# A decoder step on one core: order of the first joint products, score groups in two column strips, split first weights, another last norm, 12 matmuls ahead of the first

## The chip, the cores and the metric

The kernel runs on one core of a Trainium2 chip. Its time is that of one execution on the device, in microseconds (us). Three runs of the kernel before gave a median of 1587.6 us (1587.02 to 1588.33).

## The reference

One inference step of a two-layer decoder with 512 prompt tokens and 64 sampled tokens (8 sequences of 8), width 1024, all in float32:

```python
h = rms_norm(x, g_mix_pre)
proj = h @ w_in                                # 1024 -> 3584, split into q, f, i, g | q, k, v
rec_out = hgrn2(...)                           # 4 heads: S_t = diag(f_t) S_{t-1} + k_t v_t^T; o_t = S_t^T q_t, in chunks
attn = dilated_attention(...)                  # 8 heads of 64, three (window, dilation) patterns mixed
x = x + rms_norm(concat(rec_out, attn) @ w_out, g_mix_post)
h = rms_norm(x, g_mlp_pre)
x = x + rms_norm(square(relu(h @ w_up)) @ w_down, g_mlp_post)   # 4096 hidden
```

Outputs are the new x, the recurrent states and the new keys and values.

## The kernel before

Activations lie transposed, features on the 128 partitions and tokens along the row. The 576 tokens are cut into half 0 (320: the 64 sampled and 256 prompt tokens) and half 1 (256). Each weight block is 128x1024 float32; it comes by DMA into a ring of four slots (`w_raw`). ACT copies it to a rounded part (`w_high`), DVE subtracts that from the block (`w_rest`), and PE multiplies three times: rest by high, high by rest, high by high, 24 matmuls for 8 chunks of the contraction (lines 1261 to 1282). The activations are split into the same two parts.

Every engine has its own list of work, written by hand: all walk through one list of outputs, and a table (`steps_at`) says which further step of the layer stands behind which output. Engines meet at semaphores. Within an engine all is done in the order of the list.

In the up and down projections of the MLP, quarters 2 and 3 take both halves of tokens together by a scheme with seven products instead of eight. The hidden values are mixed into T1 to T4 on DVE (`mix`), each is split into high and rest (`mix_rest`), and `pair` computes a pair of output blocks by seven products of 12 matmuls (0 to 6 of line 1331). A product takes half a weight block, an "entry"; four of the seven are sums of blocks, which POOL adds (`sums`, lines 867 to 876). Eight entries are held at a time; `half_rest` makes the rest part of an entry. A product's result is evicted by DVE in one to three instructions. Products 2, 5 and 6 go on in the bank of product 0, 3 and 4, and wait until that has been evicted (`j_ev`). There are four such stages (two layers, two quarters) of four pairs; the first pair of a stage follows the last up projection.

The recurrence's scores of a chunk of 128 tokens are built in levels, doubling the block from 1 to 128 tokens. PE makes one score group for four stages G, two head pairs g, two halves and two layers (`lev`, line 1370): 4 matmuls of 128x192. DVE copies the results under masks into the score tile (`fill`, line 1942). For half 0 and G below 2 two matmuls of 64 columns follow (line 1376) for the sampled tokens.

At the start, x's four parts come by DMA and are split unnormed into `first_high` (ACT, line 1169) and `first_rest` (DVE); block 0 is split by ACT and DVE, blocks 1 to 3 by ACT and POOL. At the end the last norm's squares are summed on DVE, then over the partitions on PE by a matrix of ones; ACT takes the root, DVE the reciprocal (line 1757), and DVE scales eight chunks (line 1772) and adds them to x (line 1776), which goes out by DMA in four parts.

Of the kernel before, what the change touches and what calls it, by code (L numbers as in the profile page):

```python
# [14 lines left out]
P = 128  # L15
# [31 lines left out]
GEMM_BANKS = 2  # L47
JB = ((4, 5, 6, 7), (0, 1, 2, 3))
# [215 lines left out]
def steps_of(at, o):  # L264
# [27 lines left out]
    if o.l == DEPTH - 1 and o.ph == "D1B" and o.i == KC - 1:  # L292
        here.append(("norm_sum", o.l, 3, 1))
        for p in range(4):
            here += [("post", o.l, 3, 1, p), ("y_part", o.l, p)]
# [91 lines left out]
def build(nc, xT, w, par, lbr, relb, s0, kcT, vc, cst_d, msk_d, rel_d, yT, sp_o, kT_o, v_o, ss_o, rel_row, rel_scr):  # L387
# [114 lines left out]
    def entry_source(p, i):  # L502
        if i in SUM_AT and p % HC:
# [14 lines left out]
           for i, two in enumerate(((o_hh[0] + 16 * WIDE[0], o_hl[0] + 16 * WIDE[0]), (o_va[1], part(1, 8))))]  # L518
# [4 lines left out]
            [place(f"bias1_{s}", [P, 2, 512], offset=o) for s, o in enumerate((o_vt[0], o_f))]]  # L523
    first_h = place("first_high", [P, KC, WIDE[0]], F32R, offset=part(0, 8))
# [19 lines left out]
             "u_sq", "u_set", "j_sum", "j_hi", "j_lo", "j_done", "j_ev", "t_raw", "t_hi", "t_lo", "x_hi", "x_lo", "f_mul", "w_lo_0", "dv", "st_out", "k_out", "v_out", "y_out"]  # L544
# [9 lines left out]
    lo_of = {v: ("w_lo_p", v) if v else ("w_lo_0", 1) for v in range(RING)}  # L554
# [61 lines left out]
    with nc.Block() as block:  # L616
        @block.sync
        def _(sp):
# [139 lines left out]
            def y_part(l, p):  # L758
                k = 4 * l + 3
                sp.wait_ge(S["x_even"], 4 * k + p + 1)  # L760
                sp.wait_ge(S["x_odd"], 4 * k + p + 1)
# [17 lines left out]
        def _(pool):  # L779
# [98 lines left out]
            for v in range(1, RING):  # L878
                rest(v)
# [9 lines left out]
        def _(act):  # L889
# [118 lines left out]
            def after(o):  # L1008
# [26 lines left out]
                elif o.kind == "D" and o.tile == Q_ORDER[o.h][-1]:  # L1035
                    act.wait_ge(S["ev_d"], o.evn)
                    square(norm_no(o.l, 3, o.h), o.k, acc[o.h][:, o.k, :], n)

# [126 lines left out]
            def x_high(p):  # L1165
                gain = prm[:, 0, 0:KC]
                act.wait_ge(S[f"x_part{p}"], 16)
                for c in (2 * p, 2 * p + 1):
                    A.activation(first_h[:, c, :], x[:, c, 0:WIDE[0]], ACT.Copy, scale=gain[:, c:c + 1]).then_inc(S["x_hi"], 1)
# [81 lines left out]
        def _(pe):  # L1251
# [7 lines left out]
            def gemm(o):  # L1259
                h, n, bank = o.h, WIDE[o.h], bank_of(o)  # L1260
                for v in o.loads:
                    name, value = lo_of[v]
                    pe.wait_ge(S[name], value)
# [17 lines left out]
            def normed(o, c):  # L1281
                if o.n == 0:
                    pe.wait_ge(S["x_lo"], c + 1)
                    return
# [56 lines left out]
            def norm_sum(l, k, h):  # L1341
                m = norm_no(l, k, h)
                pe.wait_ge(S["ssq"], 7 * m + 7)
# [12 lines left out]
            def lev(l, h, G, g):  # L1356
# [10 lines left out]
                for i in range(2):  # L1367
                    for c in range(2):
                        t0 = (PRO[h] + c * P) // 2
                        last = pe.matmul(ps[:, 3 + i, 256 * c:256 * c + 192].rearrange("p (z t) -> p z t", z=3),  # L1370
                                         kb[h][:, 2 * g + i, pro(h, c)], qx[h][g][:, i, :, t0:t0 + 64], start=True, stop=True)
# [245 lines left out]

            def first_sum(l):
# [14 lines left out]
        def _(dve):  # L1633
# [23 lines left out]
            def mix(o):  # L1657
# [16 lines left out]
                V.tensor_tensor(t_whole(T3, c), three, four, ALU.subtract).then_inc(S["t_raw"], 1)  # L1674
# [5 lines left out]
            def pair(o, before, late):  # L1680
# [14 lines left out]
                for i in range(PRODUCTS):  # L1695
# [30 lines left out]
                    if g + ENTRIES < PRODUCTS * HC:  # L1726
                        half_rest(p + (i + ENTRIES) // PRODUCTS, (i + ENTRIES) % PRODUCTS)
# [31 lines left out]
            def post(l, k, h, p):  # L1759
# [14 lines left out]
                for c in (2 * p, 2 * p + 1):  # L1774
                    dve.wait_ge(S["nap"], scaled_before(m) + c + 1)
                    V.tensor_tensor(x[:, c, cols], x[:, c, cols], acc[h][:, c, :], ALU.add)\  # L1776
                        .then_inc(S["x_odd" if c % 2 else "x_even"], 1)

# [60 lines left out]
            def after(o):  # L1839
# [31 lines left out]
                elif o.kind == "O" or (o.kind == "D" and o.tile == Q_ORDER[o.h][-1]):  # L1871
# [3 lines left out]
                    if o.k == KC - 1:  # L1875
# [56 lines left out]
            def lev(l, h, G, g):  # L1932
# [8 lines left out]
                def fill(z, mask, s):  # L1941
                    ins = V.copy_predicated(out=right(to, s),
                                            mask=masks[:, mask, :].rearrange("p (n s) -> p n s", s=s).unsqueeze(1)
                                            .broadcast_to([P, 4, 64 // s, s]),
                                            data=got[:, :, 64 * z:64 * z + 64].rearrange("p m (n s) -> p m n s", s=s))
# [19 lines left out]
                if G == 0:  # L1965
                    if h and g == 0:
                        dve.wait_ge(S["s_out1"], 32 * l + 32)
                    ins = V.tensor_tensor(to.rearrange("p m (t two) -> p m two t", two=2),
                                          got[:, :, 0:P].rearrange("p m (two t) -> p m two t", two=2),
                                          ident.rearrange("p (t two) -> p two t", two=2).unsqueeze(1).broadcast_to([P, 4, 2, 64]),  # L1970
                                          ALU.mult)
                    own(ins)
# [164 lines left out]
            x_low(0)  # L2137
            x_low(1)
            dve.wait_ge(S["w_hi"], 1)
            V.tensor_tensor(wlo[:, 0], raw[:, 0], whi[:, 0].bitcast(F32), ALU.subtract).then_inc(S["w_lo_0"], 1)  # L2140
# [108 lines left out]
```

## Time and profile before

| | before |
|---|---|
| median of three runs | 1587.6 us |
| profiled execution | 1587.26 us, of which the span 1585.5 us |
| PE busy | 1519.8 us (96%) |
| DVE busy | 1119.0 us (71%) |
| ACT busy | 823.8 us (52%) |
| POOL busy | 218.2 us (14%) |

A share of busy time says how much an engine does, not whether it is waited for: that is in the views of waits, of the timeline and of the chain that ended last. PE's matmuls overlap in the records, so the distance of their starts tells their pace, and their duration doesn't. A float32 matmul stands there as two passes.

### The profile page before, as it was taken

How to read it: one execution, taken by the hardware profiler on the slowest of the kernel's cores; microseconds unless marked ns; L12 is line 12 of the kernel's file. 1: busy time of each engine (PE TensorE's matmuls, PEld its weight loads, DVE VectorE, ACT ScalarE, POOL GpSimd, SP SyncE). 2: the span in 40 equal slices, each digit the busy share in tenths (PEclk: the TensorE clock that was granted, in tenths of full speed). 3: DMA queues.
4: the chain of work that ended last, by engine and by line, in shares of the span. 5: the costliest groups of instructions: out<-in, count | busy, mean ns of one | idle time of the engine just before them, and what ended most of it. 6: DMA issues, size and time to landing. Idle time of an engine off the chain costs nothing.

```text
span 1585.5 us, 30113 instructions
## 1 busy us (share of the span) xinstructions
PE 1519.8 (96%) x11792; PEld 1445.1 (91%) x11792; DVE 1119.0 (71%) x2032; ACT 823.8 (52%) x1581; POOL 218.2 (14%) x224
## 2 busy tenths in 40 slices
PE   6999999999999899899999999999999998998996
PEld 6998789998999899899999987899889998998996
DVE  6884768755576777777778556878555877678765
ACT  7446654565454434446664565546645543344552
POOL 2220123000000231310003100420010013114000
PEclk9999999999999999999999999999999999999998
DMA  6644744453543122236543466345435412312562
GB/s 216 201 153 163 269 158 147 147 167 95 160 146 107 54 81 81 81 121 190 173 153 123 164 237 232 107 134 176 137 106 161 147 54 80 119 38 84 164 217 79
DMA packets 76328, 222.74 MB, mean 140 GB/s; under 512 B 7923, under 2 KB 25715, under 8 KB 76060
## 3 DMA queue, kind: packets, MB, share of 16 engines
q1 hardware_dynamic: 76188, 220.81, 42.7%
q8 instruction: 95, 1.56, 0.4%
q14 instruction: 45, 0.37, 0.1%
HBM read 208.97 MB, written 14.44 MB: 141 GB/s over the span
## 4 chain that ended last, share of the span: by engine, by line
PE 82%; DVE 9%; ACT 4%; issue 2%; DMA 1%; SPq 1%; DVEq 0%; ACTq 0%
PE ps L1277 54%; PE ps L1331 11%; PE ps L1274 7%; PE ps L1370 3%; DVE w_rest L1639 2%; PE ps L1520 1%; PE ps L1535 1%; PE ps L1507 1%; DMA kc<-kcT 1%; ACT w_high L894 1%; DVE w_rest L1646 1%; DVE reg L1772 1%; DVE norm_every L1757 1%; DVE x L1776 1%; DVE s_in L2022 1%
## 5 line engine op out<-in xcount | busy, mean ns | idle before, releaser
L1277 PE MATMUL ps<-h_high,w_rest 128*128 128x320 f32 (+1 forms) x1888 | 568.4, 301 | 3.8 <-DVE w_rest L1639 2.4
L1277 PE MATMUL ps<-h_rest,w_high 128*128 128x320 f32 (+1 forms) x1888 | 558.1, 296 | 0.0
L1277 PE MATMUL ps<-h_high,w_high 128*128 128x320 f32 (+1 forms) x1888 | 558.1, 296 | 0.0
L1639 DVE TENSOR_TENSOR w_rest<-w_raw,w_high 128x1024 fp32r<-128x1024 f32 x300 | 373.0, 1251 | 40.3 <-ACT w_high L894 40.0
L1277 PEld LDWEIGHTS ps<-h_high,w_rest 128*128 128x128 f32 x1888 | 358.0, 190 | 19.4 <-issue 12.2
L894 ACT ACTIVATE w_high<-w_raw 128x1024 fp32r<-128x1024 f32 x304 | 317.1, 1051 | 112.5 <-PE ps L1277 76.4
L1277 PEld LDWEIGHTS ps<-h_rest,w_high 128*128 128x128 f32 x1888 | 358.2, 190 | 0.5
L1277 PEld LDWEIGHTS ps<-h_high,w_high 128*128 128x128 f32 x1888 | 358.1, 190 | 0.0
L1277 PE MATMUL ps<-u_high,w_rest 128*128 128x320 f32 (+1 forms) x512 | 153.4, 300 | 0.0
L1277 PE MATMUL ps<-u_high,w_high 128*128 128x320 f32 (+1 forms) x512 | 151.5, 296 | 0.0
L1277 PE MATMUL ps<-u_rest,w_high 128*128 128x320 f32 (+1 forms) x512 | 151.5, 296 | 0.0
L1331 PE MATMUL ps<-u_high,w_rest 128*128 128x320 f32 (+1 forms) x256 | 80.7, 315 | 23.5 <-issue 23.5
L1277 PEld LDWEIGHTS ps<-u_high,w_rest 128*128 128x128 f32 x512 | 97.2, 190 | 4.2 <-issue 3.9
L1274 PE MATMUL ps<-w_rest,h_high 128*128 128x256 f32 (+1 forms) x320 | 93.7, 293 | 4.3 <-DVE w_rest L1639 4.3
L1277 PEld LDWEIGHTS ps<-u_rest,w_high 128*128 128x128 f32 x512 | 97.2, 190 | 0.1
L1277 PEld LDWEIGHTS ps<-u_high,w_high 128*128 128x128 f32 x512 | 97.2, 190 | 0.0
L1274 PE MATMUL ps<-w_high,h_rest 128*128 128x256 f32 (+1 forms) x320 | 90.0, 281 | 0.0
L1274 PE MATMUL ps<-w_high,h_high 128*128 128x256 f32 (+1 forms) x320 | 90.0, 281 | 0.0
L1824 DVE SCALAR_TENSOR_TENSOR tmp<-ps,probs_s 128x320 f32<-128x320 f32 x64 | 31.2, 488 | 80.5 <-PE ps L1277 80.5
L1331 PE MATMUL ps<-u_rest,w_high 128*128 128x320 f32 (+1 forms) x256 | 79.8, 312 | 0.0
L1331 PE MATMUL ps<-u_high,w_high 128*128 128x320 f32 (+1 forms) x256 | 79.6, 311 | 0.0
L1331 PEld LDWEIGHTS ps<-u_high,w_rest 128*128 128x128 f32 x256 | 52.6, 205 | 24.5 <-issue 24.5
(252 smaller groups left out, 2646.7 us busy)
## 6 DMA issues: line engine op xcount, KB each, us to landing
w_raw<-w SPq DMA_DIRECT2D x336, 512.0 KB, 3.6
kc<-kcT SPq DMA_DIRECT2D x16, 512.0 KB, 8.3
vc<-vc SPq DMA_DIRECT2D x16, 512.0 KB, 7.4
s_in<-s SPq DMA_DIRECT2D x8, 512.0 KB, 6.1
ss<-s_in SPq DMA_DIRECT2D x8, 512.0 KB, 6.0
bias<-rel_scratch SPq DMA_DIRECT2D x8, 512.0 KB, 5.5
rel_scratch<-rel_row SPq DMA_DIRECT2D x1, 2560.0 KB, 12.7
bias<-rel_scratch SPq DMA_DIRECT2D x8, 256.0 KB, 4.9
```

Source lines behind the costliest of these rows:

```text
L894: A.activation(whi[:, v % RING], raw[:, v % RING], ACT.Copy).then_inc(S["w_hi"], 1)
L1274: last = pe.matmul(ps[0:rows, bank, 0:256].rearrange("p (s n) -> p s n", s=2), xt[:, c, t0:t0 + rows], wt[:, slot:slot + 2, c, :], **flags)
L1277: last = pe.matmul(ps[:, bank, 0:n], wt[:, slot, c, :], xt[:, c, :], **flags)
L1331: last = pe.matmul(ps[:, bank, at_cols], wt, xt, start=(begins and c == 0 and m == 0), stop=(c == HC - 1 and m == 2), skip_group_check=True)
L1370: last = pe.matmul(ps[:, 3 + i, 256 * c:256 * c + 192].rearrange("p (z t) -> p z t", z=3), kb[h][:, 2 * g + i, pro(h, c)], qx[h][g][:, i, ...
L1507: last = pe.matmul(ps[:, 5 + s, b0 * P:(b0 + nb) * P], qa[h][r, j, pro(h, u % 2)], src[r, j, c0:c0 + nb * P], start=True, stop=True)
L1520: last = pe.transpose(dst, prob[h][:, s, j * P:j * P + P], ident)
L1535: last = pe.matmul(ps[DH * s:DH * s + DH, bank, c0:c0 + P], va[j // 2][:, j % 2, a * DH:a * DH + DH], pt[h][:, s, j * P:j * P + P], start= ...
L1639: V.tensor_tensor(wlo[:, v % RING], raw[:, v % RING], whi[:, v % RING].bitcast(F32), ALU.subtract).then_inc(S["w_lo_d"], 1)
L1646: V.tensor_tensor(half_block(wlo, e), entry_source(p, i), half_block(whi, e).bitcast(F32), ALU.subtract)\
L1757: V.reciprocal(to, to).then_inc(S["n_inv"], 1)
L1824: V.scalar_tensor_tensor(tmp[:, gate_slot[o.n], 0:n], src, 0.0, every_u[:, 0:n], ALU.max, ALU.mult)\
```

## The change

In the first pair of a joint stage, DVE evicts the first product's first part ahead of the four splits, which with the last T3 and the entries from 6 on are put between the evictions. In the first three of the four stages of the recurrence's levels, the score matmuls are made for 64 tokens at a time, in two column strips of the array, and the fills follow in two halves. At the start the gains (`par`) are loaded first and x's first part ahead of block 0, which is split in quarters between x's chunks; block 1's rest moves from POOL to DVE, and PE runs 12 matmuls of ones. At the end ACT scales the last chunks by their gain, PE adds the eighth square itself, and DVE does four multiplications and four additions.

DVE's list at the first pair of a stage, before (`t_rest` and `u_rest` the splits, `w_rest` the entries, `reg` and `ps` the evictions):

```order
L1655 TENSOR_TENSOR t_rest<-t_raw,t_high 128x256
L1655 TENSOR_TENSOR u_rest_109<-t_raw,u_high_107 128x256
L1655 TENSOR_TENSOR t_rest<-t_raw,t_high 128x256 x2
L1646 TENSOR_TENSOR w_rest<-w_raw,w_high 128x512 x2
L1701 TENSOR_TENSOR reg_55<-reg_55,ps 128x320
L1703 COPY reg_61<-ps 128x256
L1704 TENSOR_SCALAR reg_61<-ps 128x256
L1646 TENSOR_TENSOR w_rest<-w_raw,w_high 128x512
L1710 TENSOR_TENSOR reg_55<-reg_55,ps 128x320
```

DVE's list at the same place now:

```order
L1735 TENSOR_TENSOR reg_55<-reg_55,ps 128x320
L1688 TENSOR_TENSOR t_rest<-t_raw,t_high 128x256
L1739 COPY reg_61<-ps 128x256
L1740 TENSOR_SCALAR reg_61<-ps 128x256
L1711 TENSOR_TENSOR t_raw<-u_b_120,u_b_121 128x256
L1688 TENSOR_TENSOR u_rest_109<-t_raw,u_high_107 128x256
L1688 TENSOR_TENSOR t_rest<-t_raw,t_high 128x256 x2
L1749 TENSOR_TENSOR reg_55<-reg_55,ps 128x320
L1679 TENSOR_TENSOR w_rest<-w_raw,w_high 128x512
L1751 TENSOR_TENSOR reg_55<-reg_55,ps 128x320
L1679 TENSOR_TENSOR w_rest<-w_raw,w_high 128x512 x2
L1754 TENSOR_TENSOR reg_61<-reg_61,ps 128x256
```

The first eviction has moved up past all four splits and two entries, and the entries stand behind later evictions.

PE's list at a score group of half 0, before:

```order
L1277 MATMUL ps<-h_rest_54,w_high 128x320
L1277 MATMUL ps<-h_high_53,w_high 128x320
L1370 MATMUL ps<-q_mov_133,reg_55 128x192 x4
L1376 MATMUL ps<-q_mov_133,reg_55 64x96 x2
L1277 MATMUL ps<-h_high_53,w_rest 128x320
```

PE's list at the same group now:

```order
L1290 MATMUL ps<-h_rest_54,w_high 128x320
L1290 MATMUL ps<-h_high_53,w_high 128x320
L1398 MATMUL ps<-q_mov_133,reg_55 64x96 x8
L1405 MATMUL ps<-q_mov_133,reg_55 64x96 x2
L1290 MATMUL ps<-h_high_53,w_rest 128x320
```

Four matmuls of 128 columns have become eight of 64, the same shape as the two that follow.

```diff
+FIRST_RESTS = ((), (6,), (7, 8), (9,), (10, 11), (12,), (13, 14))
...
             def pair(o, before):
                 if o.k == 0:
-                    mix_rest(o.l, o.tile, HC - 1, range(4))
-                    for v in late:
-                        rest_or_halves(v)
...
                     if i == 0:
                         V.tensor_tensor(a2, a2, whole, ALU.subtract).then_inc(S["j_ev"], 1)
+                        if o.k == 0:
+                            mix_rest(o.l, o.tile, HC - 1, (T4,))
...
                             V.tensor_tensor(b2, b2, prompt, ALU.subtract).then_inc(S["j_ev"], 1)
+                        if o.k == 0:
+                            mix_last(HC - 1)
+                            mix_rest(o.l, o.tile, HC - 1, (T1, T2, T3))
...
-                    if g + ENTRIES < PRODUCTS * HC:
-                        half_rest(p + (i + ENTRIES) // PRODUCTS, (i + ENTRIES) % PRODUCTS)
+                    for e in FIRST_RESTS[i] if o.k == 0 else (g + ENTRIES,):
+                        if e < PRODUCTS * HC:
+                            half_rest(p - o.k + e // PRODUCTS, e % PRODUCTS)
...
             def lev(l, h, G, g):      # PE; G == GROUPS - 1 stays as it was
+                        for b in range(0, P, 64):
+                            t1 = (t0 + b) // 2
+                            last = pe.matmul(ps[b:b + 64, 3 + i, 256 * c:256 * c + 96].rearrange("p (z t) -> p z t", z=3),
+                                             kb[h][:, 2 * g + i, t0 + b:t0 + b + 64], qx[h][g][:, i, :, t1:t1 + 32],
+                                             start=True, stop=True)
...
                 def fill(z, mask, s):  # DVE
+                        for b in (0, 64):
+                            r = slice(b, b + 64)
+                            ins = V.copy_predicated(out=right(to[r, :, r], s), mask=..., data=...)
...
                 if G == 0:
+                    own(V.memset(to[64:P, :, 0:64], 0.0))
+                    for r in (slice(0, 64), slice(64, P)):
+                        own(V.tensor_tensor(to[r, :, r]..., got[r, :, 0:64]..., ident[r, r]..., ALU.mult))
...
-            load(0)
+            sp.dma_start(prm[:], par).then_inc(S["p_in"], 16)
             for c in range(0, KC, 2):
                 sp.dma_start(x[:, c:c + 2, 0:WIDE[0]], xT[:, c:c + 2, 0:WIDE[0]]).then_inc(S[f"x_part{c // 2}"], 16)
                 if c == 0:
-                    sp.dma_start(prm[:], par).then_inc(S["p_in"], 16)
+                    load(0)
...
+            A.activation(rn[:, 1:2], eps[:], ACT.Copy)
             act.wait_ge(S["p_in"], 16)
             x_high(0)
-            high(0)
-            for p in range(1, 4):
-                x_high(p)
+            act.wait_ge(S["w_in0"], 16)
+            for p in range(4):
+                high_part(p)
+                x_high(2 * p + 1)
+                if p < 3:
+                    x_high(2 * p + 2)
...
+            pe.wait_ge(S["one_set"], 1)
+            for _ in range(12):
+                pe.matmul(ps[:, 6, 0:P], ones[:], ones[:], start=True, stop=True)
...
             def norm_sum(l, k, h):    # PE
+                if (l, k, h) == (DEPTH - 1, 3, 1):
+                    pe.matmul(ps[:, 7, 0:WIDE[h]], ones[:], ssq[:, 0:WIDE[h]], start=True, stop=False)
+                    pe.matmul(ps[:, 7, 0:WIDE[h]], ones[:], sqs[:, 1, 0:WIDE[h]], start=False, stop=True).then_inc(S["n_ms"], 1)
...
+            def last(l, p):           # DVE, two chunks of 256 at a time
+                V.tensor_tensor(last_t[:, two, :], last_g[:, two, :], every[:, 0:WIDE[1]]..., ALU.mult).then_inc(S["last_d"], 1)
+                V.tensor_tensor(x[:, two, cols], x[:, two, cols], last_t[:, two, :], ALU.add).then_inc(S["last_d"], 1)
```

## Rows read from the trace of the kernel before

**Rows 1.** PE's waits over the span: total us, times, longest us.

```profile
PE ps L1331 <- issue: 23.5, 4, 5.9
```

**Rows 2.** Timeline of PE at one stop: start us, us, line, instruction, idle before.

```profile
543.38 0.32 PE L1331 MATMUL ps<-t_rest,w_high 128*128 128x320 f32 x1
543.53 0.31 PE L1331 MATMUL ps<-t_high,w_high 128*128 128x320 f32 x1
549.69 0.61 PE L1331 MATMUL ps<-u_high,w_rest 128*128 128x320 f32 x1 [5.85 <-issue]
550.10 0.47 PE L1331 MATMUL ps<-u_rest,w_high 128*128 128x320 f32 x1
550.36 0.47 PE L1331 MATMUL ps<-u_high,w_high 128*128 128x320 f32 x1
```

**Rows 3.** Timeline of DVE round the same stop.

```profile
542.02 0.42 DVE L1674 TENSOR_TENSOR t_raw<-u_b,u_b 128x256 f32<-128x256 f32 x1
...
543.32 1.86 DVE L1655 TENSOR_TENSOR t_rest<-t_raw,t_high 128x256 fp32r<-128x256 f32 x2
545.11 3.42 DVE L1646 TENSOR_TENSOR w_rest<-w_raw,w_high 128x512 fp32r<-128x512 f32 x2
548.45 0.47 DVE L1701 TENSOR_TENSOR reg<-reg,ps 128x320 f32<-128x320 f32 x1
```

**Rows 4.** Timeline of POOL round the same stop, first and last of four.

```profile
543.48 1.42 POOL L867 TENSOR_TENSOR w_sums<-w_raw 128x512 f32<-128x512 f32 x1 [18.35 <-DMA w_raw<-w]
...
547.94 1.71 POOL L876 TENSOR_TENSOR w_raw<-w_raw 128x512 f32<-128x512 f32 x1
```

**Rows 5.** Groups of DVE by shape: busy us, mean ns of one, idle before.

```profile
L1942 DVE COPY_PREDICATED sc<-masks,ps 128x256 f32<-128x256 uint8 x80 | 39.9, 498 | 14.4 <-PE ps L1370 11.6 <-PE ps L1376 1.8
...
L1646 DVE TENSOR_TENSOR w_rest<-w_sums,w_high 128x512 fp32r<-128x512 f32 x36 | 24.9, 692 | 7.0 <-ACT w_high L904 7.0
...
L1948 DVE COPY_PREDICATED scs<-masks,ps 64x64 f32<-64x64 uint8 x16 | 4.4, 273 | 0.2
```

**Rows 6.** Stretches: length, busy of PE, PEld, DVE, ACT, POOL; granted clock; DMA.

```profile
302.00:304.00 2.00, 0.86 (x7) 0.89 (x8) 1.90 (x4) 0.19 (x1) 0.00 (x0) 1.00 0.10 41
548.00:556.00 8.00, 6.31 (x29) 6.34 (x30) 4.78 (x10) 1.04 (x2) 1.65 (x1) 0.57 0.33 129
1574.00:1576.00 2.00, 0.52 (x2) 0.12 (x2) 0.94 (x1) 0.47 (x1) 0.00 (x0) 0.93 0.00 0
```

**Rows 7.** Timeline of PE at two score groups and the GEMMs behind them.

```profile
81.69 1.46 PE L1370 MATMUL ps<-q_mov,reg 128*128 128x192 f32 x8
...
83.55 0.42 PE L1277 MATMUL ps<-h_high,w_rest 128*128 128x320 f32 x1
...
90.69 1.46 PE L1370 MATMUL ps<-q_mov,reg 128*128 128x192 f32 x8
91.86 0.44 PE L1277 MATMUL ps<-h_high,w_rest 128*128 128x320 f32 x1
```

**Rows 8.** Timeline of PE at attention passes in two strips.

```profile
1122.73 0.31 PE L1277 MATMUL ps<-h_high,w_high 128*128 128x320 f32 x1
1122.97 1.09 PE L1535 MATMUL ps<-prob_t,va_tok 128*64 128x128 f32 x16
1123.99 0.87 PE L1520 MATMUL ps<-cst,prob 128*128 128x128 f32 x6
```

**Rows 9.** Timeline of ACT at the start.

```profile
5.71 1.28 ACT L1169 ACT_TABLE_LOAD   x1 [5.71 <-DMA prm<-par]
...
11.59 1.04 ACT L894 ACTIVATE w_high<-w_raw 128x1024 fp32r<-128x1024 f32 x1
```

**Rows 10.** The chain that ended last, its end: start us, us, what.

```profile
1573.34 0.44 DVE square_sum L1746
...
1576.85 0.88 DVE reg L1772 x2
...
1582.12 0.33 DVE x L1776
```

More of the change, by code:

```diff
@@ L294, in steps_of @@
         for p in range(4):
-            here += [("post", o.l, 3, 1, p), ("y_part", o.l, p)]
+            here += [("last", o.l, p), ("y_part", o.l, p)]
     return here
@@ L523, in build @@
             [place(f"bias1_{s}", [P, 2, 512], offset=o) for s, o in enumerate((o_vt[0], o_f))]]
+    last_g = place("last_gained", [P, KC, WIDE[1]], offset=part(0, 8))
+    last_t = place("last_scaled", [P, KC, WIDE[1]], offset=part(0, 16))
     first_h = place("first_high", [P, KC, WIDE[0]], F32R, offset=part(0, 8))
@@ L553, in build @@
     block_of = {o.evn: o.loads[0] for o in outs if o.kind == "J"}
-    lo_of = {v: ("w_lo_p", v) if v else ("w_lo_0", 1) for v in range(RING)}
+    lo_of = {0: ("w_lo_0", 4), 1: ("w_lo_1", 1), **{v: ("w_lo_p", v - 1) for v in range(2, RING)}}
     for n, v in enumerate(single[RING:]):
@@ L876, in sums @@
                         V.tensor_tensor(s3, s3, a11, ALU.add).then_inc(S["j_sum"], 1)
-            for v in range(1, RING):
+            for v in range(2, RING):
                 rest(v)
@@ L1037, in after @@
                     square(norm_no(o.l, 3, o.h), o.k, acc[o.h][:, o.k, :], n)
+                    if o.h and o.l == DEPTH - 1:
+                        A.activation(last_g[:, o.k, :], acc[1][:, o.k, :], ACT.Copy, scale=prm[:, o.l, 3 * KC + o.k:3 * KC + o.k + 1])\
+                            .then_inc(S["gained"], 1)
             def q_odd(l, h, G, g):
@@ L1342, in norm_sum @@
                 m = norm_no(l, k, h)
+                if (l, k, h) == (DEPTH - 1, 3, 1):
+                    pe.wait_ge(S["ssq"], 7 * m + 6)
+                    take(7)
+                    pe.matmul(ps[:, 7, 0:WIDE[h]], ones[:], ssq[:, 0:WIDE[h]], start=True, stop=False)
+                    pe.wait_ge(S["sq"], 8 * m + 8)
+                    pe.matmul(ps[:, 7, 0:WIDE[h]], ones[:], sqs[:, 1, 0:WIDE[h]], start=False, stop=True).then_inc(S["n_ms"], 1)
+                    return
                 pe.wait_ge(S["ssq"], 7 * m + 7)
@@ L1673, in mix, with mix_last @@
                 V.tensor_tensor(t_whole(T4, c), two, t_whole(T2, c), ALU.subtract).then_inc(S["t_raw"], 1)
-                V.tensor_tensor(t_whole(T3, c), three, four, ALU.subtract).then_inc(S["t_raw"], 1)
+                if c < HC - 1:
+                    mix_last(c)
+            def mix_last(c):
+                V.tensor_tensor(t_whole(T3, c), ub[0][:, c % 2, :], ub[1][:, c % 2, :], ALU.subtract).then_inc(S["t_raw"], 1)
             def pair_squares(o):
@@ L1678, in pair_squares, with pair @@
                     add_square(norm_no(o.l, 3, 0), k, WIDE[0])
-            def pair(o, before, late):
+            def pair(o, before):
                 p, first = o.evn, PRODUCTS * HC * (o.evn // HC)
@@ L1874, in after @@
                         add_square(m, o.k - 1, n)
-                    if o.k == KC - 1:
+                    if o.k == KC - 1 and not (o.kind == "D" and o.h and o.l == DEPTH - 1):
                         add_square(m, o.k, n)
@@ L1967, in lev @@
                         dve.wait_ge(S["s_out1"], 32 * l + 32)
[L1968 to L1972, printed above, removed]
+                    own(V.memset(to[64:P, :, 0:64], 0.0))
+                    for r in (slice(0, 64), slice(64, P)):
+                        own(V.tensor_tensor(to[r, :, r].rearrange("p m (t two) -> p m two t", two=2),
+                                            got[r, :, 0:64].rearrange("p m (two t) -> p m two t", two=2),
+                                            ident[r, r].rearrange("p (t two) -> p two t", two=2).unsqueeze(1)
+                                            .broadcast_to([64, 4, 2, 32]), ALU.mult))
                     if with_own:
@@ L2160, in _ @@
             rest(RING + 2)
-            table = {"x_sq": x_sq, "norm_sum": norm_sum, "post": post, "pre": pre, "rel": rel, "q_odd": q_odd, "q_rise": q_rise,
+            table = {"last": last, "x_sq": x_sq, "norm_sum": norm_sum, "post": post, "pre": pre, "rel": rel, "q_odd": q_odd, "q_rise": q_rise,
                      "lev": lev, "upd": upd,
@@ L2166, in rest_or_halves @@
             def rest_or_halves(v):
+                if v in pair_of and v % RING == RING - 1:
+                    return
                 if v in pair_of:
@@ L2175, in _ @@
                 if o.kind == "J":
-                    pair(o, before, late)
+                    pair(o, before)
                     before = o
```

70 lines of the change are left out of this document (48 added, 22 removed).

## The prediction

> **What bounds the kernel now.** The page's busy shares come first: the matmul engine PE is busy 96% of the span, VectorE (DVE) 71%, ScalarE (ACT) 52%. So time is won where PE stands still, or where its instructions get cheaper. The view of PE's waits says where it stands still [rows 1]: after the start, most of all in four stops of up to 5.9 us, 23.5 us together, ahead of line 1331. Next I read the timeline of PE round one of the four stops [rows 2]: the second product of the first pair ends at 543.53 + 0.31 = 543.84, the third starts at 549.69. The stop is given to "issue", which names no releaser, so the code must: the third product accumulates into the bank of the first and waits for the three evictions of the first on DVE. The timeline of DVE shows why they are late [rows 3]: ahead of them stand four splits of the mixed activations (T4, T1, T2, T3) and two half blocks of weights. The last two splits take 1.86 us and the two halves 3.42 us, and the first eviction starts at 548.45, though PE was through with its product before the second one's end at 543.84.
>
> The halves are slow because of what runs beside them: POOL adds weight blocks from 543.48 to 549.65 [rows 4]. A half of 128x512 has a mean of 0.69 us in the group that reads sums [rows 5], and here 1.7 us.
>
> The stop costs more than itself. At 1.2 GHz the matmul starts are 0.26 us apart (550.10, 550.36), before it 0.15 (543.38, 543.53) [rows 2]. The granted clock from 548 to 556 has a mean of 0.57 [rows 6], so 6.9 of these 8 us were at 1.2 GHz instead of 2.4, some 5.5 of them after PE resumed at 549.69. That is 21 matmuls by 0.115 us, 2.4 us lost. One stop so costs 5.85 + 2.4 = 8.25 us, the four 33.
>
> **Part 1, the order in the first pair.** No work is added or dropped. DVE now evicts the first part of the first product as soon as it is done, then splits T4, evicts the other two parts, forms the last T3, splits T1, T2, T3, and puts the halves 6, 7, 8 between the later evictions. In the times of [rows 3]: the slot of T3 at 542.02 goes to the first eviction (0.47), the split of T4 (which waits for ACT) keeps its place behind it, two evictions of 0.4 follow, and the third product may start at 543.8. The 5.85 us stop goes. What is late next is found by going on in the list. T3 is formed at 543.66 and releases POOL at 544.1, so POOL's four additions again fall on what comes after. T1's split is through at 544.3. T2's and T3's, and the halves 6 and 7, meet POOL. [rows 3, 4] show the pattern: each of the slow DVE instructions ends just after one POOL addition ended. With some 1.4 us for each turn: T2's split 545.8, T3's 547.2, an eviction 547.6, half 6 at 549.2, an eviction 549.7, half 7 at 550.9, half 8 (POOL over) 551.5, and the eviction of the fourth product at 552.0. The sixth product waits for just that one; PE would be ready for it at 548.5, 543.8 plus three products of 12 matmuls by 0.147 us (256/320 of it where only 256 columns move). So a new stop of 3.5 us stands behind the old one. Bounds of it: nothing if POOL did not slow DVE (three splits of 0.42, three evictions of 0.4 and three halves of 0.69 are 4.5 us from 544.0 on, so 548.5), 5.8 us if all of POOL's 6.2 us came on top.
>
> The Trainium skill, "SBUF — State Buffer", section "Who interferes with whom", says that a VectorE instruction with two SBUF inputs and a GpSimd instruction that reads SBUF cannot run at once, and that the later one waits for the whole of the other, while one with at most one SBUF input is not touched. The trace agrees: 1.7 us instead of 0.69 [rows 3, 5]; the evictions, which read PSUM, keep their 0.47 us beside POOL. By a rule of shared speed without a lock, the new stop would be nearer nothing; that is the first rival.
>
> Does the new stop lower the clock? From 302 to 304 PE is busy for 0.86 of 2 us, and the granted clock stays 1.00 [rows 6]. In the stop of 5.85 us it fell after 548 (6.9 us of the 8 from there on are slow), over 4 us into it. Against this, it falls again between 1574 and 1576 (0.93 [rows 6]), when PE has had no more than the last sum of squares to do since 1573.3 at the latest [rows 10]. So 3.5 us lies between a stop that keeps the clock and ones that lose it; bounds 0 and 2.4 us for each, and I take the middle, 1.1. Gain of part 1: 4 x (8.25 - 0.1 - 3.5 - 1.1) = 14.2 us.
>
> **Part 2, scores in two column strips.** There are 32 score groups; 24 (the first three levels) change. A group was 4 float32 matmuls of 128x192, two passes each, 8 passes in 1.17 us (90.69 to 91.86, where the GEMM goes on); eight of the groups have 4 passes of 64 columns behind them, 1.86 us in all (81.69 to 83.55) [rows 7]. It becomes 8 matmuls of 64 output columns and 96 moving ones, 16 passes. The price of strips is in the trace: the attention's 16 passes of 128x64 with 128 moving columns take 1122.97 to 1123.99, 1.02 us, 0.13 for a pair of passes, less than one 192-column pass has of 1.17/8 = 0.15, and the switch at their end is in it [rows 8]; so two strips run side by side. With a quarter of the columns less: 1.02 less 8 x 0.026 is 0.82 us, and 0.09 for the switch at the start (1122.73 to 1122.97, less 0.147). A group alone gains 1.17 - 0.91 = 0.26; one with a 64-column group behind it, which now needs no switch, 1.86 - (0.91 + 4 x 0.08) = 0.63. 16 x 0.26 + 8 x 0.63 = 9.2 us. Bound: strips one behind the other, 16 x 0.08 + 0.2 = 1.5 us a group, which loses 0.33 on sixteen and gains nothing on eight, 5 us lost.
>
> On DVE 56 fills are cut in two. A fill of 256 elements has a mean of 0.50 us, one of 64 elements 0.27 [rows 5]; by the line through both, half a fill is 0.35 and the pair 0.70, 0.2 more at most. Some of a mean is overlap with the next start, so I take 0.13: 56 x 0.13 = 7 us. Eight memsets of 256 elements and eight split multiplications, by the same rows 0.4 us for both together, bring it to 10.4 us more DVE work. It lies beside GEMMs, and DVE is free for 29% of the span. What is queued behind a fill is the rise of the queries, for which the next group waits. I charge 1.2 us; bounds 0 and the whole 10.4. Net gain 8.0.
>
> The Trainium skill, "TensorEngine Tiling (Array Packing)", section "PSUM Bottleneck", speaks against this part: packing makes the matmuls faster and not the emptying of PSUM, which can become the bound. By it the 10.4 us of DVE would come out on top and the part would lose about 1 us; that is the third rival.
>
> **Part 3, the start.** The gains load goes first and ACT's table is loaded while it flies; before, ACT began after 5.71 + 1.28 = 7.0 and got through the eight splits of x and the weight blocks 0 and 1 at 11.59 + 1.04 = 12.6 [rows 9]. The gains, x's first part and block 0 are the same bytes that stood ahead of the gains' landing, so block 0 lands at about 5.7. The eight splits of x and the two blocks took 12.6 - 7.0 = 5.6 us; one split (some 0.5) now lies ahead of block 0's landing, and quarters cost some 0.4 more than a whole: 5.7 + 5.5 = 11.2, and 0.2 for hand-overs. The rest of block 1 moves from POOL to DVE. After this the chain of squares, root and rests on ACT and DVE is as long as before, so what it gains is the shift, 1.2 us (bounds: 0 if x's last part lands later than now, 2.4 if the chain finds DVE freer). PE itself may start its first GEMM at 6.5, and the 12 matmuls on ones, which run before any input is there, may raise its clock for it; but its third GEMM still waits for that chain, so both are priced at nothing beyond the 1.2.
>
> **Part 4, the tail.** The last addition of squares (0.44 [rows 10], and a hand-over of 0.05) goes, since PE sums the eighth square itself. Eight scalings and eight additions stood from 1576.85 to 1582.12 + 0.33 [rows 10], 5.6 us; now there are four of each with 512 elements, at 0.69 us [rows 5] less some overlap, 5.3. ACT's scaling of the last chunk lies beside the sum on PE. Gain 0.5 + 0.3 = 0.8, and 0.1 for ACT's part (bounds: 0.2 if each waits for the end of the one before, 1.6 at full overlap).
>
> **Sum**, against the profiled execution's 1587.3 us (its span and 1.8 us round it; the median is 1587.6): 1587.3 - 14.2 - 8.0 - 1.2 - 0.9 = 1563.0.
>
> **Rivals.** (1) POOL does not hold the DVE up, the new stop is near nothing: 4 x 4.6 = 18.4 less, 1544.6. For it: POOL may start later; against it: the slow halves of [rows 3]. Chance 0.16. (2) The stop moves whole: the sixth product waits as long as the third did and the clock falls as well; part 1 gives nothing, 1577.2. For it: the halves still stand ahead of an eviction; against: only half 6, 7 and 8 do. 0.06. (3) DVE's added 10.4 us come out on PE, part 2 loses 1.2: 1572.2; against it, the 29% of DVE that are free. 0.10. (4) The strips run one behind the other: 1563.0 + 8 + 5 + 1.2 = 1577.2; against it [rows 8]. 0.05. (5) Slower than before: the strips also pay the switch of 0.09 us from strip to strip, and for both passes of a matmul; 16 x (0.08 + 0.09) = 2.7 us a group, 1.55 more than now, 24 x 1.55 = 37; 1563.0 + 8 + 37 = 1608. The case is slower from the point where a group costs 0.7 us more than now, since the other parts give 16.3. In [rows 8] no such switch stands between strips. 0.03. The forecast itself: 0.60.
>
> **How the numbers follow.** The forecast's own range, from the clock at the new stop (4.4 either way) and part 2's charge, is 1555 to 1570. To leave out no more than a fifth I go down to half of rival 1 and up past rival 3: 1546 to 1573. A measurement of this kernel tells 0.2%, 3.2 us, from no change. Slower 0.03 (rival 5), same 0.02 (rivals 2 and 4 at their worst), faster 0.95.
>
> **What would show it.** PE's waits would have no stop of 5.9 us at the third product, and four of 3 to 4 us at the sixth, ended by DVE; the granted clock there tells whether it fell. The score groups would show 64x96 passes in pairs, 0.9 us a group. The first GEMM would start at about 6.5. I would be wrong if the sixth product doesn't wait, if a strip group takes over 1.2 us, or if new waits of PE on DVE appear between 50 and 280 us.

## The result: 10 us of the 24 forecast

| | time, us | ratio to before |
|---|---|---|
| before | 1587.3 (1584.8 to 1588.3, 4 runs) | |
| forecast | 1563.0 (1546 to 1573) | |
| after | 1577.7 (1574.2 to 1579.7, 4 runs) | 0.9937, interval 0.9921 to 0.9953 |

The change is faster, but the time lies above the range. The profiled execution of after took 1576.5, its span is 1574.7 (before 1585.5), so 10.8 us are to be found in the traces. To place them I set PE's instructions of the two kernels side by side in their order and read how much earlier each starts in after. The growth of that lead over a stretch is what the stretch gained:

| stretch (times of before) | forecast | seen in after |
|---|---|---|
| start, to 46 us | 1.2 | 1.3 |
| scores: 46 to 119, 217 to 320, 815 to 892, 990 to 1060 | 8.0 | 0.4 + 0.1 + 2.2 - 1.1 = 1.6 |
| first two pairs of the four quarters | 14.2 | 2.7 + 2.0 + 1.6 + 1.9 = 8.2 |
| tail | 0.9 | 0.7 |
| attention between them (waits for keys from a DMA) | 0 | -1.0 |

So two terms failed, the scores by 6.4 and the first pairs by 6.0; start and tail came as forecast.

PE's waits in after (us in total, times, longest), to be held against [rows 1]:

```profile
PE ps L1345 <- DVE w_rest L1679: 12.0, 4, 3.0
...
PE ps L1398 <- issue: 3.1, 8, 0.7
PE ps L1643 <- DVE att_sq L2190: 2.9, 2, 1.5
...
PE ps L1345 <- DVE reg L1740: 2.8, 2, 2.0
...
PE ps L1345 <- DVE reg L1743: 2.1, 2, 1.2
...
PE ps L1392 <- DVE sc L2000: 1.6, 2, 0.9
PE ps L1398 <- DVE q_mov L1963: 1.5, 2, 0.8
...
PE ps L1398 <- DVE scs L2008: 0.9, 2, 0.7
...
PE ps L1360 <- DVE square_sum L1786: 0.8, 1, 0.8
```

The four stops of 5.9 us are now four of 3.0 (line 1345 is 1331 of before). Four waits for evictions (lines 1740, 1743), 4.9 us together, are new. The tail's wait for the last squares is 0.8; before it was 1.42. Ahead of the score groups (lines 1398 and 1392) PE waits 7.1 us in all, and 2.9 for att_sq. Before had 2.4 and 0.9 in the same places:

```profile
PE ps L1370 <- issue: 2.4, 7, 0.5
...
PE ps L1614 <- DVE att_sq L2129: 0.9, 2, 0.4
```

The timeline of PE at the first of the four [rows 2], and at the new wait in the second pair:

```profile
548.84 0.28 PE L1345 MATMUL ps<-t_high,w_high 128*128 128x256 f32 x1
552.12 0.55 PE L1345 MATMUL ps<-u_high,w_rest 128*128 128x256 f32 x1 [3.00 <-DVE w_rest L1679]
552.47 0.42 PE L1345 MATMUL ps<-u_rest,w_high 128*128 128x256 f32 x1
552.69 0.41 PE L1345 MATMUL ps<-u_high,w_high 128*128 128x256 f32 x1
...
561.20 0.39 PE L1345 MATMUL ps<-u_high,w_rest 128*128 128x320 f32 x1 [0.86 <-DVE reg L1740]
```

VectorE (DVE) round the same stop [rows 3]:

```profile
544.37 0.42 DVE L1688 TENSOR_TENSOR u_rest<-t_raw,u_high 128x256 fp32r<-128x256 f32 x1
544.71 3.00 DVE L1688 TENSOR_TENSOR t_rest<-t_raw,t_high 128x256 fp32r<-128x256 f32 x2
547.63 0.47 DVE L1749 TENSOR_TENSOR reg<-reg,ps 128x320 f32<-128x320 f32 x1
548.02 1.39 DVE L1679 TENSOR_TENSOR w_rest<-w_raw,w_high 128x512 fp32r<-128x512 f32 x1
549.34 0.47 DVE L1751 TENSOR_TENSOR reg<-reg,ps 128x320 f32<-128x320 f32 x1
549.74 1.96 DVE L1679 TENSOR_TENSOR w_rest<-w_raw,w_high 128x512 fp32r<-128x512 f32 x2
551.61 0.41 DVE L1754 TENSOR_TENSOR reg<-reg,ps 128x256 f32<-128x256 f32 x1
...
557.60 2.40 DVE L1679 TENSOR_TENSOR w_rest<-w_raw,w_high 128x512 fp32r<-128x512 f32 x2
...
560.64 0.41 DVE L1740 TENSOR_SCALAR reg<-ps 128x256 f32<-128x256 f32 x1
```

POOL [rows 4], first and last of four additions, and the first of the next four:

```profile
544.63 1.34 POOL L868 TENSOR_TENSOR w_sums<-w_raw 128x512 f32<-128x512 f32 x1 [19.10 <-DVE t_raw L1711]
...
548.81 1.73 POOL L877 TENSOR_TENSOR w_raw<-w_raw 128x512 f32<-128x512 f32 x1
...
556.25 1.30 POOL L868 TENSOR_TENSOR w_sums<-w_raw 128x512 f32<-128x512 f32 x1 [5.72 <-DVE w_rest L1679]
```

The list was forecast to reach the fourth product's eviction at 552.0, and that one (line 1754) ends at 551.61 + 0.41 = 552.02; the view names the half before it, which had ended at 551.70. PE was ready at 549.12, not at 548.5, so the stop is 3.0 and not 3.5. What I didn't follow is the list behind it: POOL's next four additions begin at 556.25, two halves (557.60) take 2.40 us under them ahead of the second pair's first eviction, and PE waits again at 561.20.

The stretches of after (length, busy of PE, PEld, DVE, ACT, POOL, granted clock, DMA) [rows 6]:

```profile
551.57:554.99 3.42, 2.87 (x13) 2.90 (x14) 2.59 (x6) 0.00 (x0) 0.00 (x0) 0.50 0.64 261
...
1015.80:1019.20 3.40, 3.40 (x26) 3.18 (x26) 3.40 (x4) 1.42 (x4) 1.25 (x1) 0.50 0.69 164
```

The clock is at 1.2 GHz (0.50) behind each of the four stops; PE works through 2.9, 3.4, 3.1 and 3.4 us of the low stretches, and loses half, 6.4 us. It is at 1.2 GHz behind the wait for att_sq too (1.47 us at 1013.2), and from 19.1 to 25.9 at the start.

The scores: a group that doesn't wait, and one of the full-width groups that does [rows 7]:

```profile
1032.40 0.31 PE L1290 MATMUL ps<-h_high,w_high 128*128 128x320 f32 x1
1032.64 0.88 PE L1398 MATMUL ps<-q_mov,reg 128*64 128x96 f32 x16
1033.45 0.41 PE L1290 MATMUL ps<-h_high,w_rest 128*128 128x320 f32 x1
...
876.29 1.54 PE L1392 MATMUL ps<-q_mov,reg 128*128 128x192 f32 x8 [0.72 <-DVE sc L2000]
```

From 1032.40 to 1033.45 are 1.05 us, less the 0.147 of the GEMM's last matmul 0.90: the forecast had 0.91. With the 64-column group behind it a group takes 1.23, as forecast. So the strips have the price worked out, and the gain is lost in waits, such as the 0.72 here for DVE's fill: 4.7 us more of them ahead of the score groups and 2.0 more for att_sq, and 1.7 for the low clock behind one of the latter. That is 8.4 us, about the 7.6 by which the scores stay below the strips' 9.2. DVE's fills by shape (busy us, mean ns) [rows 5]:

```profile
L2000 DVE COPY_PREDICATED sc<-masks,ps 64x128 f32<-64x128 uint8 x112 | 37.9, 338 | 3.4
...
L1993 DVE COPY_PREDICATED sc<-masks,ps 128x256 f32<-128x256 uint8 x24 | 10.7, 447 | 4.4 <-PE ps L1392 4.1
```

The 24 fills that stayed whole are shorter than the mean of before (0.45 us against 0.50), so the other 56 took 39.9 - 10.7 = 29.2 us before, 0.52 each. Cut in two they take 37.9: 8.7 us more DVE work (7 forecast). With the clearings (2.2) and the cut multiplications (6.8, before 5.5) it is 12.2 (10.4 forecast).

### The profile page after: what moved, and what is told of

It reads as the page before. It is cut to its first block, busy times and chain, and to the rows that moved or that the text cites. A ratio compares the mean times of both kernels' runs of the same rounds, so it can differ in the third digit from the quotient of the medians.

```text
span 1574.7 us, 30630 instructions
## 1 busy us (share of the span) xinstructions
PE 1516.3 (96%) x12010; PEld 1434.1 (91%) x12010; DVE 1137.8 (72%) x2099; ACT 828.1 (53%) x1593; POOL 221.3 (14%) x223
## 4 chain that ended last, share of the span: by engine, by line
PE 73%; DVE 16%; issue 4%; ACT 4%; DMA 3%; SPq 1%; DVEq 0%; ACTq 0%
PE ps L1290 49%; PE ps L1345 9%; PE ps L1287 5%; DVE w_rest L1672 3%; DVE w_rest L1679 2%; PE ps L1549 1%; PE ps L1536 1%; PE ps L1564 1%; DVE sc L2000 1%; DMA kc<-kcT 1%; DMA w_raw<-w 1%; ACT w_high L895 1%; DVE norm_every L1797 1%; PE ps L1392 1%; DVE reg L1812 1%
## 5 line engine op out<-in xcount | busy, mean ns | idle before, releaser
L1290 PEld LDWEIGHTS ps<-h_high,w_rest 128*128 128x128 f32 x1888 | 358.5, 190 | 18.3 <-issue 11.4
L1290 PEld LDWEIGHTS ps<-u_high,w_rest 128*128 128x128 f32 x512 | 97.2, 190 | 4.2 <-issue 3.9
L905 ACT ACTIVATE w_high<-w_raw 128x512 fp32r<-128x512 f32 x76 | 45.2, 625 | 55.0 <-PE ps L1345 55.0
```

The source lines that it names most:

```text
L905: A.activation(half_block(whi, e), entry_source(p, i), ACT.Copy).then_inc(S["j_hi"], 1)
L1290: last = pe.matmul(ps[:, bank, 0:n], wt[:, slot, c, :], xt[:, c, :], **flags)
```

## The experiments

Times are medians; each ratio is to runs of before on the same chip (1587.3 to 1588.0).

**The parts by themselves.** Each of the first three is the kernel before with the edits of its parts alone. Their cores:

```diff
p1_only   +FIRST_RESTS = ((), (6,), (7, 8), (9,), (10, 11), (12,), (13, 14))
p2_only   +for b in (0, 64): ... ps[b:b + 64, ...96], kb[...64], qx[...32];  +fill and multiply by strips
p34_only  +12 matmuls on ones, block 0 in quarters, rest of block 1 on DVE;  +last(l, p), gained by ACT
```

> The kernel before (1587.3 us) with the new order of the first pair alone. Theory A (the stop moves to the sixth product, a second one appears in the second pair, and the clock falls each time): the gain is what the aligned traces show in the four first pairs, 2.7 + 2.0 + 1.6 + 1.9 = 8.2, so 1579.1. Rival B (the forecast's 14.2, the rest being lost elsewhere by the other parts): 1573.1.

> The kernel before with the two-strip scores alone. Theory A (VectorE's cut fills make the queries late, and PE waits for them): the stretches of scores give 1.6 in all, so 1585.7. Rival B (the waits come from the new phase of the start and of the first pairs, and the strips alone are worth the forecast's 8.0): 1579.3.

> The kernel before with the new start and the new tail alone. By the aligned traces the start gives 1.3 and the tail 0.7: 1585.3. Rival: if the clock that falls at 19 us falls here too and the start is worth nothing, 1586.6. PE would be at full clock from about 5.4 us, and lose it at about 19.

Measured: p1_only 1582.3 (0.9971, 0.9957 to 0.9985), p2_only 1581.3 (0.9965, 0.9952 to 0.9979), p34_only 1583.2 (0.9977, 0.9966 to 0.9987). By stretches p1_only gains 2.7 + 3.7 + 1.3 + 1.5 = 9.2 in the first pairs, and theory A holds there. Its ten runs spread from 1578.6 to 1586.6, though, and follow the mean granted clock: four at 0.993 took 1578.6 to 1580.7, five at 0.987 to 0.989 took 1583.8 to 1586.6. The profiled one is the fastest. In it the same stop of 3.0 us is once followed by no low clock at all:

```profile
653.00:656.00 3.00, 0.04 (x1) 0.00 (x0) 3.00 (x6) 0.63 (x1) 1.48 (x1) 1.00 0.40 135
656.00:660.00 4.00, 3.94 (x29) 3.97 (x30) 3.49 (x8) 1.10 (x2) 0.80 (x1) 1.00 0.40 161
```

In p2_only the scores give 1.1 us, as theory A has it, and yet the time fell by 5.6 (by the ratio). The rest came in the first pairs (4.1 + 2.0), whose order this kernel doesn't change. POOL, DVE and PE of p2_only at the first of them show why:

```profile
546.36 1.49 POOL L867 TENSOR_TENSOR w_sums<-w_raw 128x512 f32<-128x512 f32 x1 [19.91 <-DMA w_raw<-w]
```

```profile
544.64 0.75 DVE L1663 TENSOR_TENSOR t_rest<-t_raw,t_high 128x256 fp32r<-128x256 f32 x2
545.40 1.29 DVE L1654 TENSOR_TENSOR w_rest<-w_raw,w_high 128x512 fp32r<-128x512 f32 x2
```

```profile
547.86 0.38 PE L1331 MATMUL ps<-u_high,w_rest 128*128 128x320 f32 x1 [2.71 <-issue]
```

The weights landed later, POOL began at 546.36 instead of 543.48 [rows 4], the two splits and two halves took 2.04 us instead of 5.28 [rows 3], and the stop was 2.7 instead of 5.85. So the old stop has no fixed length: in the three profiles of kernels that keep the old order (p2_only, p34_only, and cut_only below) it was 5.9 six times, 4.8 three times, 3.8 once and 2.7 twice.

In p34_only the start gains 1.3, and PE has the full clock from 5.4 us on and loses it at 19.06, as in after; some of the rest is again two shorter stops (2.7 and 4.8).

**The fills cut, the scores not.**

```diff
-data=got[:, :, 64 * z:64 * z + 64]
+for b in (0, 64): ... data=got[r, :, 64 * z + b // 2:64 * z + b // 2 + 32]
```

> The kernel before, with PE's full-width scores kept, but VectorE's fills and the multiplication by the identity cut by strips as in the change. Theory A (the cut fills alone cost PE the difference between the forecast's 9.2 and the 1.6 seen): about 7 us slower, 1594. Rival B (the cut fills are hidden, and PE waits because strips bring it earlier to a chain that has no slack): 1587.3.

Measured 1592.4 (1.0034, 1.0021 to 1.0048). The scores lose 8.9 us by stretches, 1.5 of them by a clock that fell behind a wait of 2.1 us which it survives elsewhere; shorter stops in the first pairs give 3.9 back. Theory A holds: cutting the fills costs PE some 7 us.

**One fill for both strips.** The masks and the identity are zero outside a strip's own block, so the fill may read each strip's 32 scores twice:

```diff
-for b in (0, 64): ... out=right(to[r, :, r], s), data=got[r, :, 32 * z:32 * z + 32]
+out=right(to, s)...(e n) s, data=got[:, :, 32 * z:32 * z + 32]....unsqueeze(2).broadcast_to([P, 4, 2, 32 // s, s])
```

> The changed kernel (1577.7 us), with its strips on PE, but each fill and the multiplication by the identity done for both strips by one instruction over 128 partitions, which reads each strip's scores twice and lets the mask (zero outside a strip's own block) pick. VectorE so has as many fills as before the change. Theory A (the cut fills are what takes the strips' gain): the 7.5 us that they cost alone come back, 1570. Rival B (PE would wait in the scores in any case, since strips bring it earlier to the same chain): at most 2 us, 1576.

Measured 1569.5 (0.9892, 0.9873 to 0.9911). By stretches the scores now give 10.4 against before, PE's waits ahead of the score groups fall from 7.1 to 3.2 us, and those for att_sq from 2.9 to 0.7. Theory A holds. (The multiplication took two instructions here, not one.) The fills of bc:

```profile
L1998 DVE COPY_PREDICATED sc<-masks,ps 128x256 f32<-128x256 uint8 x56 | 29.3, 523 | 0.8
```

**The first pairs: POOL later, evictions first, no additions.**

```diff
gate   -pool.wait_ge(S["t_raw"], 4 * HC * (p // HC + 1))
       +pool.wait_ge(S["t_lo"], 4 * HC * (p // HC + 1))
order  -FIRST_RESTS = ((), (6,), (7, 8), (9,), (10, 11), (12,), (13, 14))
       +FIRST_RESTS = (((), (), (), (6,), (7,), (8, 9), (10,)), ((11, 12), (13,), (14,), (15,), (16,), (17, 18), (19, 20)),
       +               ((21, 22), (23,), ...))
noadd  -V.tensor_tensor(s1, s3, a22, ALU.add)    (and the other three, where p % HC > 0)
       +V.memset(s1, 0.0)
```

> The changed kernel, with POOL's additions for the second pair held until VectorE is through with the last split T3 (before: until T3 is formed). Theory A (POOL's additions slow VectorE's two-input instructions, and that is the new stop): T2's and T3's splits take 0.42 us each instead of 3.0 for both, the halves 6, 7 and 8 meet POOL instead, and the stop at the sixth product shrinks from 3.0 to about 1.9 us; four times 1.1 and a little of the clock, 1572. Rival B (the stop is VectorE's own work, whatever POOL does): 1577.7.

> The changed kernel, POOL as it is, but in the first pair half 6 is formed behind the fourth product's eviction instead of behind the second's, 7 behind the fifth's, and each later half as much later, until the third pair has caught up; so an eviction never waits behind more than one half. Theory A (what makes PE stop is the order, evictions queued behind halves): the stop at the sixth product falls from 3.0 to under 0.5 us, the one in the second pair (0.9 to 1.95) is gone, the clock stays; 12 + 4.9 + some 5 of clock, 1556. Rival B (VectorE has no room here, and PE then waits for the halves instead): new waits for the rests of the weights in the first two pairs, less than a third of it, 1571 or more.

> The changed kernel (1577.7 us), in which POOL's four additions for the second to last pair of each quarter are left out: three clearings and one small clearing stand in their place (so the joint products use wrong sums of weights). Theory A (POOL's two-input additions hold up VectorE's two-input instructions): T2's and T3's splits take 0.42 us, a half 0.69, the stops at the sixth product and in the second pair go: 12 + 4.9 and some 5 of clock, 1556. Rival B (a shared memory slows both a little, whatever POOL does there): the clearings, which write as much, slow VectorE too, and most of the stops stays, 1572 or more.

Measured: gate 1574.5 (0.9925, 0.9908 to 0.9941), order 1567.3 (0.9873, 0.9858 to 0.9888), noadd 1554.8 (0.9796, 0.9778 to 0.9815). DVE of gate:

```profile
545.07 0.75 DVE L1688 TENSOR_TENSOR t_rest<-t_raw,t_high 128x256 fp32r<-128x256 f32 x2
...
546.14 1.72 DVE L1679 TENSOR_TENSOR w_rest<-w_raw,w_high 128x512 fp32r<-128x512 f32 x1
...
548.17 3.07 DVE L1679 TENSOR_TENSOR w_rest<-w_raw,w_high 128x512 fp32r<-128x512 f32 x2
```

The splits are quick and the three halves slow, as theory A has it. The stop is 2.2 instead of 3.0 (1.9 expected), but the wait in the second pair grew to 1.5 to 1.9, so that the whole is 3 us and not 5.5. DVE of noadd:

```profile
546.41 0.75 DVE L1693 TENSOR_TENSOR t_rest<-t_raw,t_high 128x256 fp32r<-128x256 f32 x2
...
547.48 0.68 DVE L1684 TENSOR_TENSOR w_rest<-w_raw,w_high 128x512 fp32r<-128x512 f32 x1
...
548.48 1.29 DVE L1684 TENSOR_TENSOR w_rest<-w_raw,w_high 128x512 fp32r<-128x512 f32 x2
```

POOL of noadd at the same place:

```profile
546.30 1.70 POOL L857 MEMSET w_sums<- 128x512 f32 x3 [19.08 <-DVE t_raw L1716]
```

With clearings in place of additions nothing slows DVE, both waits go, and the first pairs gain 24 us over after. The clearings are through in 1.70 us, where the additions took 5.9, so only the two splits and the first half lie beside them; these three keep their time. It is the additions, then, and not POOL's writing. The Trainium skill, "SBUF — State Buffer", section "Who interferes with whom", says the same: a VectorE instruction with two SBUF inputs contends with a GpSimd instruction that reads SBUF, not with one that only writes it. Whether a POOL instruction that reads one input holds DVE up too, no run here tells.

In order the stops at the sixth product are gone (0.0), the clock stays up in all first pairs, but half of the gain is lost two pairs on: I had let the halves catch up there two at a time, and evictions waited behind two again (1.2 and 1.5 us). Theory A holds for the place, but not for the 1556 us. Rival B's waits for the rests of the weights did not come: the new waits are for evictions.

**The clock.** Matmuls on ones in PE's idle time, ahead of the sixth product (clockfill), ahead of the first sum of squares (fill), and none at all (nowarm):

```diff
clockfill  +if o.k == 0 and i == 5: for _ in range(11): pe.matmul(ps[:, spare, 0:P], ones[:], ones[:], ...)
fill       +for _ in range(8): pe.matmul(ps[:, 6, 0:P], ones[:], ones[:], ...)    (in first_sum)
nowarm     -for _ in range(12): pe.matmul(ps[:, 6, 0:P], ones[:], ones[:], ...)
```

> The changed kernel with 11 matmuls on ones in PE's stop ahead of the sixth product of each first pair; the stop itself stays. Theory A (the clock's fall is paid on top of the stop): in the changed kernel's trace PE runs at the lower clock for 2.9, 3.4, 3.1 and 3.4 us after the four stops, which loses half of it, 6.4 us; that comes back, 1571. Rival B (the clock has little to do with the missing gain, or falls all the same): 1577 to 1579.

> The changed kernel with 8 more matmuls on ones, in PE's idle time of 1.8 us ahead of the first sum of squares. Theory A (that idle time is what lowers the clock at 19 us): the clock stays, the 15 slow matmuls from 21.8 to 25.8 go, 1.8 us faster, 1576. Rival B: PE then waits for VectorE's rests instead, no gain in the start.

> The changed kernel without its 12 warm-up matmuls. Theory A (the first two GEMMs wait for ACT and VectorE in any case, and the early full clock is lost again at 19 us): the first GEMM runs at the lower clock, the third starts at the same time (21.4 us), and if the clock is up by then, the 1.8 us of slow matmuls behind it go: up to 1.8 us faster, 1576. Rival B (the warm-up is needed): the slow clock reaches into the third GEMM, up to 3 us slower.

Measured: clockfill 1574.2 (0.9910, 0.9897 to 0.9924), fill 1577.7 (0.9948, 0.9930 to 0.9965), nowarm 1580.1 (0.9959, 0.9944 to 0.9975). PE and the stretch behind it in clockfill:

```profile
549.60 2.62 PE L1333 MATMUL ps<-ones 128*128 128x128 f32 x22
552.74 0.39 PE L1350 MATMUL ps<-u_high,w_rest 128*128 128x256 f32 x1 [0.52 <-DVE reg L1759]
```

```profile
552.70:556.00 3.30, 3.26 (x24) 3.26 (x25) 3.06 (x6) 0.63 (x1) 0.07 (x1) 1.00 0.51 202
```

The sixth product starts as late as ever, the clock stays at 2.4 GHz in all four places, and these stretches gain 1.1 + 1.4 + 2.3 + 1.7 = 6.6 us over after (6.4 expected). The median gained 3.5, since in its profile the clock fell behind other waits instead (at 972 and 1074). Theory A holds for what a fall costs; where the clock falls differs from execution to execution. In fill the same stop as in after was followed by twice the low stretch:

```profile
551.00:557.50 6.50, 5.93 (x25) 5.96 (x26) 3.63 (x8) 0.63 (x1) 1.73 (x2) 0.50 0.35 141
```

At the start rival B of fill held: the slow matmuls behind 21.8 became fewer and PE was 0.7 us ahead at 25.8, but level again at 46, where it waits for DVE's rests. Without the warm-up PE is 0.9 behind there, but this need not be the warm-up: in this profile ACT waits 1.01 us for a part of x, which it doesn't in after, and its chain is 0.9 later from there on.

```profile
7.74 0.56 ACT L1173 ACTIVATE first_high<-x,prm 128x320 fp32r<-128x320 f32 x1 [1.01 <-DMA x<-xT]
```

The median is 2.5 us higher; the intervals of nowarm and after overlap, so what the warm-up is worth stays open.

**Together.** best1 takes bc, gate and the new order; best2 spreads the catching up and adds fill; best3 moves two additions of squares:

```diff
best1  FIRST_RESTS = (((), (), (6,), (7,), (8,), (9, 10), ()), ...)    (+ bc + gate)
best2  ..., ((11, 12), (13,), (14,), ... one each ..., (25,)), ((26, 27), (), ...))    (+ fill)
best3  -if i == 3 and before ...: pair_squares(before)
       +if i in (4, 6) and before ...: add_square(..., 2 * before.k + i // 6, ...)
```

> All three edits together: one fill for both strips, POOL held until the last split, and halves behind the evictions. If both theories A hold: 1577.7 - 7.5 - 22 = 1548. If both rivals hold: above 1568.

> The kernel with one fill for both strips, POOL held and halves behind evictions (1558.4 us), with the halves kept three products late up to the fourth pair, where POOL adds nothing more, and the 8 matmuls on ones at the start. If the order is still what makes the third pair wait: its stops (0.4, 1.2 and 1.5, 1.2 in the two quarters, 6 us in all) go, and 1.8 at the start: 1551. Rival (VectorE has no room left): new waits for the rests of weights later in the quarter, 1558.

> The fastest kernel so far (1554.1 us) with VectorE's two additions of squares, which stand together ahead of the fifth product's eviction in the last quarter of a layer, put behind that eviction and behind the seventh's. If the waits of 1.5 and 2.0 us before the seventh product come from them: 7 us less, 1547. Rival (VectorE is full there, the wait moves to another product): 1552 or more.

Measured: best1 1558.4 (0.9818, 0.9805 to 0.9832), best2 1554.1 (0.9793, 0.9774 to 0.9813), best3 1547.4 (0.9740, 0.9727 to 0.9753). best1 fell short of 1548 by what order had lost. best2 gained 4.2 of the 7.4 expected: in the last quarter of each layer waits of 1.5 and 2.0 us were left. They went with best3, so they came from the squares. PE's longest waits in best3:

```profile
PE ps L1289 <- DVE w_rest L1676: 4.3, 2, 2.1
PE ps L1400 <- issue: 3.4, 6, 1.6
PE ps L1292 <- DVE w_rest L1676: 2.4, 2, 1.3
```

No wait over 0.7 us is left in the joint products, the clock stays up there, and the first pairs gain 7.5 + 7.0 + 7.5 + 7.4 = 29.4 us against before, of the 33 that the forecast took for the whole of the stops. best3's five runs lie within 1.1 us. It beats both kernels.

## Why the prediction was wrong

**Part 1, the step that failed is the end of the list.** Removing the old stop, POOL's pattern of 1.4 us a turn and the new stop behind the sixth product came as worked out, within 0.5 us. I stopped at that product. Two halves further on met POOL's next additions ahead of the second pair's first eviction; noadd and best3, which take away the one or the other, have no wait there. That is 4.9 us. The second slip is the clock: 1.1 us each, the middle between a stop that keeps the clock and ones that lose it, where clockfill shows 1.6 each. Together that is 6.9; the stop itself was 0.5 shorter each than forecast, which takes 2 off; about 1 us stays unplaced.

**The base was one execution's.** I took four stops of 5.85 to 5.9 as the property of the kernel. They depend on when a transfer lets POOL begin, and on whether the clock falls behind them, for 3.4 us or 6.8 or not at all. Medians of the parts by themselves therefore differ from their own stretches: p1_only gives 4.6 (by the ratio) against 9.2, p2_only 5.6 against 1.1.

**Part 2, the step that failed is "I charge 1.2 us".** PE's side was right to 0.01 us a group, DVE's added work was 12.2 us instead of 10.4, and it came out on PE for some 7: cut_only loses it with PE's scores as they were, and bc wins it back (10.4 in the scores, where 9.2 gross were forecast). The free 29% of DVE is a mean over the span. In the scores DVE's queue holds what the next group waits for. Rival 3, the work coming out on PE, was the nearest of the rivals by its mechanism, and I gave it 0.10. The rule of the Trainium skill behind it ("TensorEngine Tiling (Array Packing)", "PSUM Bottleneck") warned of the right place, the emptying of PSUM. bc shows that the strips need not cost this: a fill of it writes 128x256 elements, twice what two half fills write, and yet its 56 fills take 29.3 us, as the whole ones of before did. What counted was the number of instructions and the time they take in that queue. Rivals 2 and 4 gave 1577.2, nearly the time that came, by mechanisms that did not: the new stop is 3.0 and not 5.9, and the strips have the price of two side by side.

**Part 3 and 4** were right in size (1.3 and 0.7) and in what moved: ACT is through with block 1 at 11.52 (11.4 forecast), and the four multiplications and four additions take 5.4 us (5.3 forecast). I had priced the warm-up at nothing beyond that; the clock that it raises is lost at 19 us behind a wait of 1.8.

**What would have shown it was named**: new waits of PE on DVE between 50 and 280 us are there.

## What to carry to other kernels

A stop that goes uncovers the next one, and the list of the engine that caused it has to be followed until it has caught up, not until the next stop. Work added to an engine that is free on the whole is dear where that engine's queue feeds the critical one: price it by the queue of that stage, and look first for a form with no more instructions (a broadcast read with a mask that is zero where the data is wrong). And before a stop is taken as a base, look at whether its length depends on a transfer: several executions, or a profile of a kernel that leaves the place alone, tell.

## What the runs showed of the hardware

- A DVE instruction of 128x256 with two SBUF inputs took 0.42 us, and 1.5 beside POOL's additions of 128x512; beside POOL's clearings of 128x512 (noadd, at 546) two took 0.75 together, as they do alone (p2_only, at 544.64).
- The low clock (1.2 GHz) followed PE waits of 1.47 (at 1013), 1.82 (at 17) and 3.0 us, but not always: a wait of 2.1 us (at 301) and one of 3.0 (p1_only, at 653) kept 2.4 GHz. Matmuls on ones in the wait of 3.0 us kept it in all four places of clockfill.
- A predicated copy of 128x256 that reads its data twice by a broadcast dimension took 0.52 us, as the plain ones did in the same 56 places of before, and two of 64x128 0.68.
